# A decoder step with a mixture of experts: early sums for one tile only, the gate weights last, shared parts from round six, and another tile order in the tail

### Which function is being tuned?

```python
    y = swiglu(h, w_sh13, w_sh2)
    for e in range(N_EXPERTS):
        y = y + combine[:, e:e + 1] * swiglu(h, w_exp13[e], w_exp2[e])
...
        h = layer_norm(DN_ALPHA * h + moe(...), ln2_g[i], ln2_b[i])
        h = h + jax.nn.sigmoid(h @ w_ple_gate[i]) * (pe @ w_ple_in[i])
```

### Which lines change?

In the tail the 64-row tile goes first (`LAST_ORDER`). Only that tile keeps early sums: its choices 0 and 1 are loaded ahead and added by VectorE. For each later tile GpSimd adds choices 0, 1 and 2 to each other (`sum_three`), and VectorE adds choices 3 to 7 and then that sum to `m`: six additions per tile, as before. All 4 MB of the gate weights are loaded near the end of the loop, after the embeddings and the last down weights; TensorE waits for the embeddings alone before it starts on them, and for the gate weights before the first gate product. Part 0 of the shared expert runs ahead of the loop, and parts 1 to 12 in rounds 6, 8, ... 28. Three small moves ahead of the loop change the order of the router, of list making and of one-hot building.

```diff
-LAST_ORDER = [0, 1, 2, 3, 4]
+LAST_ORDER = [4, 0, 1, 2, 3]
...
-        PART_ROUNDS = [1 + 11 * n // 4 for n in range(len(SHARED_PARTS))]
+        PART_ROUNDS = [-1] + [4 + 2 * n for n in range(1, len(SHARED_PARTS))]
...
-                if g == 11:
-                    sp.wait_ge(sh_done, 1)
-                    sp.dma_start(wpg[:, 0:6, :], gate_w[:, 0:6, :]).then_inc(fin_in, 16)
...
-            load_unit(0)
-            load_unit(1)
+            load_choice(0, 0, y_pair[0][0], yu_in[0])
             sp.wait_ge(up, last_round(NE - 4) + 1)
-            for n in range(2, 5):
-                load_unit(n)
+            sp.dma_start(wpin, a["w_ple_in"][0].rearrange("(k p) n -> p k n", p=P)).then_inc(emb_in, 16)
+            sp.dma_start(pnat[:, 0:4, :], a["p_prompt"].rearrange("a b (t p) n -> p (a b t) n", p=P)).then_inc(emb_in, 16)
+            sp.dma_start(pnat[0:NS, 4, :], a["p_sample"].rearrange("a b t n -> (a b t) n")).then_inc(emb_in, 16)
             sp.wait_ge(down, 2 * (last_round(NE - 5) + 1))
             load_2(NE - 2, 2)
             load_2(NE - 1, 3)
-            load_unit(5)
-            sp.wait_ge(up, last_round(NE - 3) + 1)
+            sp.wait_ge(sh_done, 1)
             sp.wait_ge(list_ready, ROUNDS)
-            sp.dma_start(wpg[:, 6:, :], gate_w[:, 6:, :]).then_inc(fin_in, 16)
...
-            for n in range(6, 10):
-                load_unit(n)
+            sp.dma_start(wpg, gate_w).then_inc(fin_in, 16)
+            load_choice(0, 1, y_pair[0][1], yu_in[1])
             sp.wait_ge(up, ROUNDS)
             load_choices(0, 2, 5, first_in)
             sp.dma_start(g2, a["ln2_g"].partition_broadcast(P)).then_inc(norm2_in, 16)
             sp.dma_start(b2, a["ln2_b"].partition_broadcast(P)).then_inc(norm2_in, 16)
             load_choices(0, 5, 6, fifth_in)
-            sp.wait_ge(y_added, len(EARLY_UNITS))
-            load_choices(1, 2, 5, tile_in[1])
             load_choices(0, 6, 8, last_in_)
-            load_choices(1, 5, 8, tile_in[1])
-            for i in range(2, NT):
-                sp.wait_ge(y_summed, i - 1)
-                load_choices(i, 2, 8, tile_in[i])
+            for i in range(1, NT):
+                if i == 2:
+                    sp.wait_ge(y_added, EARLY)
+                if i >= 2:
+                    sp.wait_ge(y_summed, i - 1)
+                for j in range(EARLY):
+                    load_choice(i, j, y_pair[i % 2][j], three_in[i])
+                load_choices(i, 2, 3, three_in[i])
+                load_choices(i, 3, 8, tile_in[i])
...
+            def sum_three(i):
+
+                r = ROWS[LAST_ORDER[i]]
+                first, second = y_pair[i % 2]
+                pool.wait_ge(three_in[i], 48)
+                link(nc.gpsimd.tensor_tensor(first[0:r], first[0:r], second[0:r], ALU.add))
+                nc.gpsimd.tensor_tensor(first[0:r], first[0:r], y_place[i % 2][0][0:r], ALU.add).then_inc(three_summed, 1)
...
+                if i + 1 < NT:
+                    sum_three(i + 1)
                 if i >= 1:
                     add_gated(i - 1)
...
-            shared_up(AHEAD[0], {2: first_ranks, 5: lambda: turn_h(NT - 1)})
-            router(MIX_ORDER[-1])
+            shared_up(AHEAD[0], {2: first_ranks, 5: lambda: turn_h(NT - 1), 7: lambda: router(MIX_ORDER[-1])})
...
+            shared_part(0)
             for k in range(UNROLL):
                 expert(0, k, first=True)
...
-            pe.wait_ge(fin_in, 80)
+            pe.wait_ge(emb_in, 48)
...
             turn_h2(0)
+            pe.wait_ge(fin_in, 16)
             for q, t in enumerate(LAST_ORDER):
...
                         ins.then_inc(gate_up, 1)
+                    if q + 1 < NT:
+                        turn_h2(q + 1)
                     continue
...
-            for n in range(5, len(EARLY_UNITS)):
-                add_unit(n)
-            dve.wait_ge(norm2_in, 32)
-            dve.wait_ge(y_added, len(EARLY_UNITS))
+            add_early(1)
+            dve.wait_ge(y_added, EARLY)
...
+                    dve.wait_ge(tile_in[i], 16 if i % 2 == 0 else 16 * (TOPE - EARLY - 1))
+                    for j in range(EARLY + 1, TOPE):
+                        link(v.tensor_tensor(m[0:r, t, :], m[0:r, t, :], y_place[i % 2][j - EARLY][0:r], ALU.add))
+                    dve.wait_ge(three_summed, i)
+                    ins = v.tensor_tensor(m[0:r, t, :], m[0:r, t, :], y_pair[i % 2][0][0:r], ALU.add)
```

More of the change, by code:

```diff
@@ L459, in build @@
         wo1 = at(LG + 72 * KB, KT * 512).rearrange("p (k n) -> p k n", k=KT)
-        yu = [at(where, D) for where in (GATE, PV + 28 * KB)] + [at(LG + 4 * KB * i, D) for i in range(4)]
+        yu = [at(where, D) for where in [LG + 16 * KB + 4 * KB * i for i in range(4)] + [GATE + 4 * KB, PV + 20 * KB]]
+        y_pair = [[at(GATE, D), at(PV + 28 * KB, D)], [at(PV + 16 * KB, D), at(PV + 24 * KB, D)]]
         ylate = [at(LG + 32 * KB, (TOPE - EARLY) * D).rearrange("p (j n) -> p j n", j=TOPE - EARLY)]
         y_place = [[ylate[0][:, j, :] for j in range(TOPE - EARLY)], yu]
-        wpin = at(LG + 16 * KB, 2 * D).rearrange("p (k n) -> p k n", k=2)
+        wpin = at(LG, 2 * D).rearrange("p (k n) -> p k n", k=2)
         g2, b2 = at(LG + 56 * KB, D), at(LG + 60 * KB, D)
         h2T = [at(PV + (8 + 4 * s) * KB, D).rearrange("p (k n) -> p k n", k=KT) for s in range(2)]
-        pnat = at(LG + 24 * KB, NT * PLE).rearrange("p (t n) -> p t n", t=NT)
+        pnat = at(LG + 8 * KB, NT * PLE).rearrange("p (t n) -> p t n", t=NT)
         peT = at(LG + 64 * KB, 2 * NTOK).rearrange("p (k n) -> p k n", k=2)
@@ L608, in build @@
         rank_made = sem("ranks_summed")
-        yu_in = [sem(f"early_choice_in{b}") for b in range(6)]
+        yu_in = [sem(f"early_choice_in{j}") for j in range(EARLY)]
+        three_in = [sem(f"first_three_choices_of_tile_in{i}") for i in range(NT)]
+        three_summed = sem("first_three_choices_summed")
+        emb_in = sem("embeddings_in")
         y_added = sem("early_choices_added")
@@ L695, in late_count @@
             return len(AHEAD) + LATE.index(t) + 1
-        EARLY_UNITS = [(j, t) for j in range(EARLY) for t in LAST_ORDER]
-        UNIT_BUFFER = [n % 6 for n in range(len(EARLY_UNITS))]
-        UNIT_USE = [n // 6 + 1 for n in range(len(EARLY_UNITS))]
         def parts_of(k):
@@ L863, in _, with load_choice @@
                 load_four(g)
-                if g == 11:
-                    sp.wait_ge(sh_done, 1)
-                    sp.dma_start(wpg[:, 0:6, :], gate_w[:, 0:6, :]).then_inc(fin_in, 16)
[L868 to L872, removed]
+            def load_choice(i, j, dest, done):
+                t = LAST_ORDER[i]
                 choice_landed(sp, j)
-                b = UNIT_BUFFER[n]
-                sp.dma_start(yu[b][0:ROWS[t]], y_dram[j * NTOK + P * t:j * NTOK + P * t + ROWS[t], :]).then_inc(yu_in[b], 16)
+                sp.dma_start(dest[0:ROWS[t]], y_dram[j * NTOK + P * t:j * NTOK + P * t + ROWS[t], :]).then_inc(done, 16)
             def load_choices(i, j0, j1, done):
@@ L894, in _ @@
             load_2(NE - 1, 3)
-            load_unit(5)
-            sp.wait_ge(up, last_round(NE - 3) + 1)
+            sp.wait_ge(sh_done, 1)
             sp.wait_ge(list_ready, ROUNDS)
-            sp.dma_start(wpg[:, 6:, :], gate_w[:, 6:, :]).then_inc(fin_in, 16)
-            sp.dma_start(wpin, a["w_ple_in"][0].rearrange("(k p) n -> p k n", p=P)).then_inc(fin_in, 16)
-            sp.dma_start(pnat[:, 0:4, :], a["p_prompt"].rearrange("a b (t p) n -> p (a b t) n", p=P)).then_inc(fin_in, 16)
-            sp.dma_start(pnat[0:NS, 4, :], a["p_sample"].rearrange("a b t n -> (a b t) n")).then_inc(fin_in, 16)
-            for n in range(6, 10):
-                load_unit(n)
+            sp.dma_start(wpg, gate_w).then_inc(fin_in, 16)
+            load_choice(0, 1, y_pair[0][1], yu_in[1])
             sp.wait_ge(up, ROUNDS)
@@ L1917, in _ @@
             make_list(0, 0)
-            shared_up(AHEAD[2], {2: lambda: regroup_list(0, 0, 7), 4: lambda: make_list(0, 1), 6: lambda: regroup_list(1, 1, 7)})
+            shared_up(AHEAD[2], {2: lambda: regroup_list(0, 0, 7), 5: lambda: make_list(0, 1), 7: lambda: regroup_list(1, 1, 7)})
             make_list(0, 2)
@@ L2470, in _ @@
                 make_meta(e, e)
+                make_pieces(e, e, 7)
                 one_hot(0, e + 1)
-                make_pieces(e, e, 7)
                 shared_act(AHEAD[e])
@@ L2501, in expert, with add_early @@
                     shared_part(n)
-                if last:
-                    for n in {UNROLL - 2: (0, 1, 2, 3), UNROLL - 1: (4,)}.get(k, ()):
-                        add_unit(n)
[L2506 to L2513, removed]
+                if last and k == UNROLL - 2:
+                    add_early(0)
+            def add_early(j):
+                t = LAST_ORDER[0]
+                r = ROWS[t]
+                dve.wait_ge(yu_in[j], 16)
+                if j >= 1:
+                    dve.wait_ge(y_added, j)
```

(12 more changed lines are left out.)

### What did one profiled run look like?

The page is one execution under the profiler, slowest core; times in us unless marked ns, Lnnn a source line. Parts: engine busy times, 40 slices in busy tenths (PEclk is TensorE's granted clock), DMA queues, the critical chain, the costliest instruction groups (busy, mean ns, idle before and its releaser), DMA issues.

```text
span 1309.1 us, 21773 instructions
## 1 busy us (share of the span) xinstructions
PE 1224.9 (94%) x7601; PEld 521.9 (40%) x7601; DVE 672.7 (51%) x1502; ACT 309.1 (24%) x590; POOL 429.3 (33%) x546
## 2 busy tenths in 40 slices
PE   7999989999997799997999999999999989988897
PEld 3555544455454544552333333333333222222343
DVE  1337849956885446664433443433443433325784
ACT  1137584443452301210111110110111111111211
POOL 4454537012332000015434344344344433431021
PEclk9989999999996999998999999999999999998899
DMA  8262220032111491163999999999999999999741
GB/s 265 63 189 60 54 89 1 1 128 74 48 46 30 165 362 45 35 255 123 367 347 412 414 413 397 408 412 417 412 408 415 415 411 405 408 398 366 284 136 41
DMA packets 92816, 317.94 MB, mean 243 GB/s; under 512 B 42409, under 2 KB 44237, under 8 KB 76328
## 3 DMA queue, kind: packets, MB, share of 16 engines
q1 hardware_dynamic: 68816, 268.61, 53.3%
q0 software_dynamic: 23904, 48.03, 10.3%
HBM read 298.65 MB, written 30.60 MB: 252 GB/s over the span
## 4 chain that ended last, share of the span: by engine, by line
PE 67%; DMA 12%; DVE 8%; issue 6%; POOL 4%; ACT 2%; SPq 0%; DVEq 0%; POOLq 0%; PEldq 0%; ACTq 0%
PE ps L1818 17%; PE ps L1453 12%; PE ps L1833 8%; DMA y_rows<-arena 5%; PE ps L1744 4%; PE ps L1439 4%; POOL arena L1055 3%; DMA arena<-in_w_exp 3%; PE ps L1425 3%; PE ps L1547 3%; DVE arena L2540 2%; PE ps L1598 2%; PE ps L1702 2%; DMA arena<-y_rows 2%; PE ps L1621 2%
## 5 line engine op out<-in xcount | busy, mean ns | idle before, releaser
L1818 PE MATMUL ps<-arena 128*32 128x512 f32 x3072 | 349.2, 607 | 21.5 <-issue 15.3
L1055 POOL DMA_INDIRECT arena<-h_rows,arena x192 | 195.1, 1016 | 323.9 <-DVE arena L2361 270.7
L1126 ACT ACTIVATE arena<-ps 128x512 f32<-128x512 f32 (+11 forms) x274 | 123.7, 483 | 364.4 <-PE ps L1425 190.7
L1818 PEld LDWEIGHTS ps<-arena 128*32 128x32 f32 x3072 | 102.2, 112 | 240.8 <-issue 240.8
L1833 PE MATMUL ps<-arena 128*32 128x512 f32 x1536 | 176.8, 601 | 5.8 <-DMA arena<-in_w_exp 5.2
L1453 PE MATMUL ps<-arena 128*128 128x512 f32 (+1 forms) x368 | 159.8, 589 | 0.0
L2348 DVE TENSOR_SCALAR arena<-ps,arena 128x9 f32<-128x9 f32 x48 | 10.9, 226 | 224.0 <-issue 216.3
L1349 ACT ACTIVATE arena<-ps 128x256 f32<-128x256 f32 x48 | 18.4, 383 | 380.0 <-PE ps L1818 380.0
L1453 PEld LDWEIGHTS ps<-arena 128*128 128x128 f32 x368 | 68.4, 190 | 83.0 <-issue 82.4
L1833 PEld LDWEIGHTS ps<-arena 128*32 128x32 f32 x1536 | 52.9, 111 | 120.0 <-issue 113.9
L2488 DVE TENSOR_TENSOR arena<-ps,arena 128x256 f32<-128x256 f32 x48 | 20.3, 423 | 122.2 <-ACT arena L1349 122.2
(11 more groups left out here) (232 smaller groups left out, 1400.9 us busy)
## 6 DMA issues: line engine op xcount, KB each, us to landing
arena<-in_w_exp SPq DMA_DIRECT2D x64, 2048.0 KB, 18.1
arena<-in_w_exp SPq DMA_DIRECT2D x64, 1024.0 KB, 15.7
arena<-y_rows SPq DMA_DIRECT2D x21, 512.0 KB, 9.9
arena<-in_w_in SPq DMA_DIRECT2D x5, 2048.0 KB, 8.7
arena<-in_x_prompt SPq DMA_DIRECT2D x8, 512.0 KB, 6.3
arena<-in_w_out SPq DMA_DIRECT2D x2, 2048.0 KB, 12.3
arena<-h_rows,arena POOLq DMA_INDIRECT x192
arena<-in_w_ple_gate SPq DMA_DIRECT2D x1, 3072.0 KB, 29.0
```

The source lines that it names most:

```text
L1055: pool.indirect_dma_start(out=xg[k % 2][:, 256 * j:256 * j + 256], out_offset=None, in_=h_quarters, in_offset=bass.IndirectOffsetOnAxis(ap ...
L1126: return nc.scalar.activation(out, in_, ACT.Copy, scale=scale)
L1818: ins = mm(ps[k % 2][w, :], xgT[k % 2][:, kk, w], w13[c % 4][:, kk, :], start=(kk == 0), stop=(kk == KT - 1))
```

### What were the times without the change?

| | |
|---|---|
| median of 3 runs | 1315.85 us (1311.09 to 1317.74) |
| the profiled execution, its own time | 1310.78 us |
| its span in the profile | 1309.1 us |
| PE busy | 1224.9 us (94%) |
| DVE busy | 672.7 us (51%) |
| POOL busy | 429.3 us (33%) |
| chain that ended last | PE 67%, DMA 12%, DVE 8%, issue 6%, POOL 4% |
| 900 to 1100 us: PE busy, DMA share, GB/s | 187.04 us, 1.01, 411 |
| 1200 to 1220 us: PE busy, granted clock, DMA share | 14.91 us, 0.74, 0.96 |
| 1220 to 1240 us: PE busy, granted clock, DMA share | 13.89 us, 0.74, 0.66 |

### What was expected?

It took TensorE and DMA together to bound the loop, and transfers, then each tile's VectorE, TensorE, GpSimd chain, the tail. Loop 4 us and tail 6.6 us saved made about 11 us: 1304.5 us, range 1296 to 1313.

### Did it help?

New time over old: 1.0116, so slower.

The changed kernel takes 1329.29 us (median; 1327.44 to 1332.56) against 1313.99 us of the kernel before, measured beside it. The ratio is 1.0116, with a 95% interval of 1.0096 to 1.0136: about 15 us slower. The profiled execution after has a span of 1326.4 us (its own time: 1328.06 us), the one before 1309.1 us.

The account below looks back on a forecast made before the run.

Parts of the forecast that it names:

- VectorE's additions per tile stay six: Tail: VectorE still makes six additions per tile, so GpSimd's two extra ones got no term in the sum.
- the strongest way to be wrong: Tail: GpSimd's two additions slow VectorE's or come late, 4 us on each of four tiles, about 1325 us; slower 0.06.
- a gain of 6.6 us in the tail: Tail: minus 4.4 and 4.7 us of PE waits, plus 3.5 us added, about 1 us less behind the last product.
- PE's waits for the norm: Tail: some 2 us added where PE waits for VectorE, part of the 3.5 us added.
- the first tile is half as large: Start of tail: smaller tile, loads not waiting for ten early sums; VectorE's norm done some 15 us sooner.
- the order moves the small tile's gate products without changing the sum: Tail: the small tile's 7.09 us of gate products move to the front, the sum unchanged.
- behind the last product: End of tail: about 1 us less after the last product.
- The loop's size: Loop: 3 MB of gate weights leave it; stalls and slower products cost some 8.5 us, half counted as saved, 4 us.
- PE's wait for the embeddings: Start of tail: PE no longer waits for transfers queued behind the gate weights; some 4.4 of 5.34 us go.
- a wait that was to go altogether: Tail: PE's 4.74 us wait for the first norm goes, as VectorE finishes before PE is through with the embeddings.

### Why was the prediction wrong?

The prediction was 1304.5 us, 11 us faster; the kernel is about 15 us slower (1329.29 us, ratio 1.0116). The main cause is two things in the tail of nearly the same size: GpSimd's two additions per tile hold back VectorE's instructions beside them (14.8 us: without these additions the kernel took 1314.45 us), and the 64-row tile at the front makes the start and the end of the tail longer (14.3 us: with the old order alone it took 1315.03 us). With both undone it took 1300.74 us, so that the rest of the change gains 12 to 13 us, but with choices 1 and 2 of four tiles left out. If VectorE added these eight itself, at 1.25 us each, 10 us would come back: by this estimate, which no run tried, the rest gains 2 or 3 us.

- That VectorE's additions per tile stay six was true of their number and wrong as a price. The two additions per tile that moved to GpSimd stand at nothing in the sum. In the trace an addition of 128x1024 on GpSimd takes 2.33 us, and the norm instruction of VectorE that starts 0.12 us later ends 1.08 us after it, at 3.29 instead of 1.28 us; GpSimd's next addition waits for it in turn and takes 3.21 us. Two such additions per tile in four tiles add 16 us to the chain. When the additions were moved beside VectorE's own, the norm fell back to 1.28 us, five VectorE additions rose from 6.25 to 10.31 us, and the kernel took 1329.24 us. On VectorE the two additions would take 2 x 1.25 us per tile, an estimate from its own additions; on GpSimd they delayed VectorE by 4. The Trainium skill states this rule (SBUF — State Buffer, Summary: rules for kernel authors): where a VectorE instruction has two SBUF inputs and a GpSimd instruction reads SBUF, the second one to issue is blocked until the first finishes. The trace agrees, with those 3.29 and 3.21 us. The prediction named this effect as the strongest way to be wrong, at 4 us per tile, which is what was measured, and gave a slower kernel a chance of 0.06 only. Its 1325 us for that case came near the result, but with a gain of 6.6 us in the tail and nothing for the tile order. PE's waits for the norm, some 2 us in the sum, were 14.2 us ahead of the four later tiles (5.30, 4.49, 3.39 and 1.05).

- That the first tile is half as large, and VectorE's norm of it some 15 us sooner, was wrong: that norm ended at 1230.73 us instead of 1231.00. A load of 64 rows moved at 208 GB/s and loads of 128 rows at 401, with the DMA engines full in both, already in the trace of the kernel before. With the small tile first, the end of the loop (1190 to 1202 us) moved 181 GB/s; with tile 0 first and twice the bytes, 374. The first norm statistics began 25.4 us after the loop's last product with the small tile first (26.6 before), and 18.1 with tile 0 first. VectorE is no quicker with the small tile either: 1.22 us for an addition of 64 rows, 1.23 for one of 128. That the loads of 64 rows also delay what is queued with them is read from the times: the gate weights landed 35.0 us after their issue with the small tile first and 26.2 with tile 0 first, and the first tile's second early choice, issued between 1174 and 1175 us in both traces, was added at 1208.51 and at 1201.90. No run measured it alone. The Trainium skill says on its page SBUF — State Buffer (Door 1: the DMA port swizzle) that partitions 0 to 63 reach only half of the DMA ports, and gives 196 GB/s measured at 1 MiB for them; the 208 GB/s here, in a load of 1.5 MB, are close to it.

- That the order moves the small tile's gate products without changing the sum would hold for a tail in which TensorE never waits. Here it waits for VectorE's norm ahead of every tile, and what counts is what follows the last norm: 18.1 us with the 64-row tile last, 23.5 us with a 128-row tile last, 5.4 us more. The prediction looked behind the last product, where it put about 1 us less; that was right (6.7 us before, 5.2 after) but it is not where the order costs.

- The loop's size was about right, but not for the reason given. Some 4 us were forecast from taking 3 MB of gate weights out of it, as half of what two stalls of 2.21 and 3.31 us near its end cost; the last product ended 3.1 us sooner in the trace after, and 2.1 to 4.9 us sooner in the four other traces of kernels with the same loop. Those two stalls stayed, at 2.15 and 5.47 us. What went is a wait of 5.20 us for expert weights, 38 us after the gate weights had been issued (at 1041.84 us), which the prediction did not count; in its place the five traces of the new loop wait 0.45 to 3.49 us. That the number came out is luck in part, and that the gate weights, and not the shift of the shared parts, did it was not tried. The wait that went, in the trace before:

```profile
1079.78 6.49 PE L1833 MATMUL ps<-arena 128*32 128x512 f32 x32 [5.20 <-DMA arena<-in_w_exp]
```

The two stalls that stayed, in the trace after:

```profile
1118.40 7.07 PE L1819 MATMUL ps<-arena 128*32 128x512 f32 x64 [2.15 <-issue]
...
1156.76 9.77 PE L1819 MATMUL ps<-arena 128*32 128x512 f32 x64 [5.47 <-issue]
```

- PE's wait for the embeddings went as forecast: 0.91 us instead of 5.34. It bought nothing while VectorE was late, as PE then waited 12.98 instead of 4.74 us for the first norm, a wait that was to go altogether.

The terms of the prediction add up to 10.6 us, which from 1315.85 gives 1305.3 us and not 1304.5; it changes nothing here.

### What carries over to other kernels?

An idle GpSimd is no free adder for a busy VectorE: where both read two operands from SBUF, price the GpSimd instruction at nearly its own length on VectorE's chain (2.0 of 2.33 us here), or look for a place where VectorE is really idle, which no run here tried. Before a half-height tile is moved to a place that waits for transfers, read its GB/s beside that of a full one. Which tile comes last should be asked of the chain that bounds the tail: here the smallest one left the least work behind the last norm (18.1 us against 23.5).

### What did the runs show of the hardware that was not expected?

- The DMA share, the mean busy share of the 16 DMA engines, does not tell the rate: it was 1.00 to 1.03 at 181, 208, 374 and 401 GB/s. Only the GB/s column showed that 64-row loads were slow.
- Two engines that hold each other back share the loss by turns: GpSimd's addition of 2.33 us made VectorE's instruction 2.0 us longer (3.29 instead of 1.28), and that one made GpSimd's next addition 0.9 us longer (3.21 instead of 2.33).
